# Order of the down projection around a 256-wide chunk in two feed-forward networks

**Profile.** One profiled execution on the slowest core, in us unless ns is written; L12 is line 12 of the kernel. 1 busy time (PEld: TensorE's weight loads), 2 busy tenths in 40 slices (PEclk: granted clock), 3 DMA queues, 4 the chain that ended last, 5 costly groups with the idle time before them and its releaser, 6 DMA issues.

```text
span 2107.8 us, 33796 instructions
## 1 busy us (share of the span) xinstructions
PE 2071.2 (98%) x13712; PEld 1723.4 (82%) x13712; DVE 1047.8 (50%) x1861; ACT 818.4 (39%) x1665; POOL 945.1 (45%) x734
## 2 busy tenths in 40 slices
PE   8999999999999999999999999999999998999998
PEld 7878888778978888778877888888888887888886
DVE  6173565525473465535464554533422645534574
ACT  5424335454423335555422323345423422233244
POOL 4633433232443433232365666543444346576533
PEclk9999999999999999999999999999999999999999
DMA  7522223122222223122233323342233133233322
GB/s 248 177 66 81 78 68 100 41 80 81 81 82 70 88 68 94 47 78 73 81 109 111 99 81 100 110 135 81 66 114 100 60 100 100 100 120 100 100 70 90
DMA packets 98685, 196.69 MB, mean 93 GB/s; under 512 B 3681, under 2 KB 12257, under 8 KB 98145
## 3 DMA queue, kind: packets, MB, share of 16 engines
q1 hardware_dynamic: 95072, 183.25, 26.6%
q10 hardware_dynamic: 3456, 11.27, 1.6%
HBM read 192.41 MB, written 2.10 MB: 92 GB/s over the span
## 4 chain that ended last, share of the span: by engine, by line
PE 55%; DVE 3%; ACT 1%; issue 0%; DMA 0%; DVEq 0%; ACTq 0%
PE ps L1038 14%; PE ps L1040 14%; PE ps L1039 14%; PE ps L1066 3%; PE ps L1067 3%; PE ps L1068 3%; PE ps L1179 1%; PE ps L1319 1%; PE ps L1187 0%; PE ps L1196 0%; PE ps L1342 0%; DVE work L1812 0%; PE ps L1362 0%; DVE zl L1807 0%; PE ps L1351 0%
## 5 line engine op out<-in xcount | busy, mean ns | idle before, releaser
L988 POOL TENSOR_TENSOR wl<-raw,wh 128x512 fp32r<-128x512 f32 (+2 forms) x676 | 873.4, 1318 | 1038.5 <-ACT wh L1417 1028.6
L1417 ACT CAST wh<-raw 128x512 fp32r<-128x512 f32 (+2 forms) x692 | 378.5, 604 | 622.4 <-PE ps L1040 436.3
L1038 PE MATMUL ps<-xh,wh 128*128 128x512 f32 (+1 forms) x1376 | 515.0, 374 | 6.7 <-DVE work L1910 5.5
L1040 PE MATMUL ps<-xh,wl 128*128 128x512 f32 (+1 forms) x1376 | 509.5, 370 | 0.0
L1039 PE MATMUL ps<-xl,wh 128*128 128x512 f32 (+1 forms) x1376 | 509.1, 370 | 0.0
L1038 PEld LDWEIGHTS ps<-xh,wh 128*128 128x128 f32 x1376 | 259.7, 189 | 53.0 <-DVE work L1910 6.3
L1040 PEld LDWEIGHTS ps<-xh,wl 128*128 128x128 f32 x1376 | 259.5, 189 | 44.5
L1039 PEld LDWEIGHTS ps<-xl,wh 128*128 128x128 f32 x1376 | 259.7, 189 | 42.2
L1038 PE MATMUL ps<-wh,xh 128*128 128x512 f32 (+1 forms) x608 | 239.0, 393 | 0.2 <-issue 0.2
L1039 PE MATMUL ps<-wl,xh 128*128 128x512 f32 (+1 forms) x608 | 234.3, 385 | 0.0
L1040 PE MATMUL ps<-wh,xl 128*128 128x512 f32 (+1 forms) x608 | 234.3, 385 | 0.0
(11 more groups left out here) (296 smaller groups left out, 2985.0 us busy)
## 6 DMA issues: line engine op xcount, KB each, us to landing
raw<-w_in SPq DMA_DIRECT2D x58, 1024.0 KB, 5.2
raw<-w_out SPq DMA_DIRECT2D x20, 1024.0 KB, 5.0
raw<-f1g SPq DMA_DIRECT2D x10, 1024.0 KB, 5.2
raw<-f1u SPq DMA_DIRECT2D x10, 1024.0 KB, 5.1
raw<-f1d SPq DMA_DIRECT2D x10, 1024.0 KB, 5.1
raw<-f2g SPq DMA_DIRECT2D x10, 1024.0 KB, 5.1
raw<-f2u SPq DMA_DIRECT2D x10, 1024.0 KB, 5.1
raw<-f2d SPq DMA_DIRECT2D x10, 1024.0 KB, 5.0
```

Of the source, the lines that this page charges most:

```text
L988: pool.tensor_tensor(wl[s], source(u, k), wh[s].bitcast(F32), ALU.subtract).then_inc(low_done, 1)
L1038: pe.matmul(o, still[0], move[0], start=k0 + k == 0, stop=False)
L1040: mm = pe.matmul(o, still[1], move[0], start=False, stop=k0 + k == b.ktiles - 1)
L1417: act.copy(wh[:, v % 3, k, 0:width], source(v, k)).then_inc(high_done, 1)
```

**Starting point.**

| what | value |
|---|---|
| time, median of 3 runs (lowest, highest) | 2108.47 us (2107.33, 2111.15) |
| the profiled execution: its time, its span | 2109.61 us, 2107.8 us |
| PE busy, mean granted clock | 2071.2 us (98%), 0.997 |
| DVE, ACT, POOL busy | 1047.8, 818.4, 945.1 us |
| POOL, a low part of 128 x 512 | 1318 ns mean |
| weights of the down projection, issue to landing | 5.1 us |
| DVE reads of the seven products of chunk 0, spacing in the steady part (six matmuls each) | 1.36 us |
| u0 ends, g1 ends on PE, first network | about 1063.3 us, 1074.2 us |

**Reference program.**

```python
def swiglu(x, w_gate, w_up, w_down):
    return (jax.nn.silu(x @ w_gate) * (x @ w_up)) @ w_down
...
        f = swiglu(rms_norm(h, ffn1_pre_g[i]), ffn1_w_gate[i], ffn1_w_up[i], ffn1_w_down[i])
        h = h + 0.5 * rms_norm(f, ffn1_post_g[i])
        m = hybrid_mixer(...)
        h = h + rms_norm(m, mix_post_g[i])
        f = swiglu(rms_norm(h, ffn2_pre_g[i]), ffn2_w_gate[i], ffn2_w_up[i], ffn2_w_down[i])
```

**Change tried.** The down projection of chunk 0 and its weight sums move behind the gate of chunk 1 and behind its up projection, so the order is g0, u0, g1, weight sums 0, u1, d0, weight sums 1, g2, d1, u2. From there on nothing is reordered. As the activations of chunk 1 are now split while those of chunk 0 are still in use, the seven half-size activation parts of the 256-wide chunk have buffers of their own (`few_h`, `few_l`), laid over three tensors of the first block.

```diff
-        causal = sb("causal", [P, SEQ])
-        rope_table, v_n = sb("rope_table", [P, 2, SEQ]), sb("v_n", [P, T, 512])
+        with (nc.sbuf_tensor("causal", [P, SEQ], F32) as causal, nc.sbuf_tensor("rope_table", [P, 2, SEQ], F32) as rope_table,
+              nc.sbuf_tensor("v_n", [P, T, 512], F32) as v_n):
+            pass
+
+        few_h, few_l = sb("few_h", [P, 7, 256], F32R), sb("few_l", [P, 7, 256], F32R)
...
-            last, seven = len(chunks) - 1, None
+            last = len(chunks) - 1
+            sevens_of = [Seven(w_cols(wd, c, width // P, 0, D), width // P, i == 0) for i, (c, width) in enumerate(chunks[:-1])]
             for i, (c, width) in enumerate(chunks):
                 add(Block(w_cols(wg, 0, KD, c, width), KD, width, "tr", "x", "silu", "act", SG, banks=width // P))
-                if i:
-                    add(Part(seven, 0, 1, 2) if i == last else seven)
+                if i == 1:
+
+                    add(Sums(sevens_of[0]))
+                elif i:
+                    add(Part(sevens_of[i - 1], 0, 1, 2) if i == last else sevens_of[i - 1])
                 add(Block(w_cols(wu, 0, KD, c, width), KD, width, "tr", "x", "times_gate", "dve", i == last,
                           banks=width // P))
...
-                if i < last:
-                    seven = Seven(w_cols(wd, c, width // P, 0, D), width // P, i == 0)
-                    add(Sums(seven))
+                if i == 1:
+                    add(sevens_of[0])
+                if 0 < i < last:
+                    add(Sums(sevens_of[i]))
...
         def half_parts(s, h):
 
+            if h == 1:
+                return [t[:, s:s + 1, :] for t in (few_h, few_l)]
             return [t[:, s % 4, 0:256 * h].rearrange("p (k t) -> p k t", t=256) for t in ((yh, yl) if s > 2 else (zh, zl))]
```

More of the change, by code:

```diff
@@ L655, in ffn @@
                 if i == last:
-                    add(Part(seven, 3))
+                    add(Part(sevens_of[i - 1], 3))
                 if i == 0:
                     load_gains(*gains)
-                if i < last:
-                    seven = Seven(w_cols(wd, c, width // P, 0, D), width // P, i == 0)
-                    add(Sums(seven))
+                if i == 1:
+                    add(sevens_of[0])
+                if 0 < i < last:
+                    add(Sums(sevens_of[i]))
             c, width = chunks[last]
```

**Effect.** The edit cost 0.53% of the run time.

The changed kernel takes 2120.44 us (median of six runs, 2119.11 to 2122.74), the kernel before 2109.81 us beside it (six runs, 2107.33 to 2112.81). The ratio is 1.0053 with a 95% interval of 1.0042 to 1.0064: slower by about 11 us. The profiled execution has a span of 2117.3 us against 2107.8, and a mean granted clock of 0.994 against 0.997.

A forecast was written before the change was run, and what follows sets the result against it. TensorE was taken as 98% busy, so only its waits could move the time. New waits and low clock of 22 us minus 15 us removed gave 7 us slower, rounded down a little: 2114.5 us, range 2106 to 2120.

The forecast's parts named there:

- the two old waits: TensorE in each network: 2.9 us in d0 for VectorE's first read, 2.8 us at g2; about 7 us each with clock, removed.
- the low clock: TensorE's clock at 0.50 for about 2.9 us after the first wait in d0, some 1.5 us more for each network.
- a new and larger wait: TensorE in d0, after four pieces: VectorE splits all of chunk 1 before reading the first product; about 9.5 us per network.
- The end of the splits: VectorE finishing chunk 1's splits, slowed by GpSimd, ahead of its first read of d0: put near 1099 us.
- the new term: TensorE's added time in d0: about 9.5 us of wait and 1.5 us of low clock, 11 us per network, 22 in all.
- The way to the other side: GpSimd disturbs chunk 1's splits little, they end near 1092, wait 2 us, kernel 2098 us; faster by over 0.2%: chance 0.18.
- Late weights: d0's raw weights load late, delaying sums and low parts: with splits moved, waits stay 5 us or more, kernel 2105 or more.
- The new buffers: Buffers for the 256-wide chunk's activations cost time by where they lie: up to the whole 10 us loss, 2115 to 2120 us.

**Why the prediction was right in its way and wrong in its size.**

(g, u and d are gate, up and down of a chunk: d0 is the down projection of chunk 0, u1 the up projection of chunk 1, the 256-wide one.)

**The main cause.** The changed kernel is 0.53% slower (2120.44 against 2109.81 us) because VectorE, which works strictly in its order, now has the splits of the 256-wide chunk (the sums, casts and subtractions that make the high and low parts of its activations) standing ahead of its first reads of d0's products, and TensorE may not add a third product to a bank before the first has been read. TensorE stands still 11.2 us in one network and 11.7 us in the other. With the same instructions, but the splits behind those reads, both waits vanished and the kernel took 2095.27 us, 0.69% less than before; with thirteen of the eighteen operations of the splits moved the waits were 3.7 and 3.4 us and the time 2104.55 us.

**That the two old waits go** was right. TensorE's 5.8 us on VectorE's reads in d0 and 5.5 us at g2 are gone from the trace. They were sized, with the low clock behind them, at 15 us in all. The low clock was put at 2.9 us for each network. In the first network of the kernel before it was at 0.50 all through 1081.5 to 1084 us, and the means of the windows on either side, 0.85 and 0.97, add 0.75 and 0.15 us of it, so 3.4 us:

```profile
1079.00:1081.50 2.50, 0.78 (x2) 0.72 (x3) 1.57 (x3) 2.50 (x6) 2.50 (x3) 0.85 0.65 200
1084.00:1086.50 2.50, 2.50 (x12) 2.05 (x11) 1.03 (x2) 0.00 (x0) 2.50 (x3) 0.97 0.00 0
```

It was 3.4 us too behind the first wait in the second network (a mean of 0.66 from 1745 to 1750 us), and about 3.4 us once more there, behind the wait at g2, which the prediction did not count (0.71 from 1775 to 1780 us and 0.95 over the next 5 us). So the whole was nearer 16.4 us: 11.3 us of waits and about 5.1 us of clock (half of three times 3.4 us).

**That a new and larger wait comes, and where,** was right in its mechanism: raw weights of d0 late, four weight sums, then all splits ahead of the first read, stretched by GpSimd. The end of the splits was put near 1099 us, and the first read started at 1099.12. That the two agree so closely is luck, as two errors cancelled. The queue was to begin near 1084.5 us and began at 1083.19, because the raw weights landed at 1077.57 and not at 1079 (from 1079 on, four sums of 1.21 us would in fact end at 1083.8). And it was to last 14.5 us and lasted 15.9.

**The step that failed is the size of the new term:** "a wait of about 9.5 us, and 1.5 us of low clock, 11 us for each network". The wait measured 11.2 and 11.7 us. Its end was right, by that luck, and its start was wrong: u1 was taken to end at 1085 and the first four pieces of d0 at 1090.5, and TensorE ran dry at 1088.7. In the kernel before, the ends of u0 and g1 had been read as 1063.3 and 1074.2 us, though VectorE's last read of u0 starts at 1061.35 and the first matmul of d0, behind g1, at 1072.04; each later TensorE time carried these two microseconds. The low clock cost about 2.2 us in the first network (half speed from 1099.9 to about 1104.3) and 1.4 in the second. The new term so comes to 22.9 plus 3.6, 26.5 us where 22 was said; with 16.4 taken off, 10.1 us slower where 7 was said. Between the two profiled executions the span grew by 9.5 us and between the medians by 10.6, so this sum holds to about a microsecond, no closer. Two smaller parts of the miss lie outside the sum. One microsecond had been rounded off it for splits that might run undisturbed, and the kernel before, taken at 2108.47 us from three runs, has a median of 2109.81 in six. The forecast was 2114.5 us, and the measured 2120.44 us lies 0.4 us above the upper end of the range, 2120.

**The way to the other side,** that GpSimd disturbs the splits little and that the kernel takes 2098 us, describes what did not happen. With GpSimd nearly idle during d0 (low parts of its weights on 8 of 512 columns) the reads began 6.7 us behind u1's first product in place of 15.9, the waits were 3.6 us in all in place of 22.9, and the kernel took 2100.26 us in one run. So its price was about right, and the contention that decides between the two sides was in the rows: 7.4 us between two products before, and 6.9 after.

**Two rivals fell, one of them in part.** Late weights alone are not the cause: the sums of d0 waited 4.5 us for their DMA in the changed kernel and 4.68 us in the one with the splits moved, where TensorE did not wait in d0 at all. They may still be part of the size. VectorE took u1's first product at 1083.19 us, right behind the weight sums, when u1 was already at its end; in the kernel before, it took it 5.3 us ahead of that end. An estimate from these times is that the weight sums held the queue up by some 5 us, and no run separates what that added to the wait. The new buffers: alone, in the old order, they gave a ratio of 1.0011 (0.9998 to 1.0025), with the old waits in place.

**What to carry to other kernels.**

When a stage moves, list for every engine what now stands ahead of the instruction that frees the next buffer. Here the splits for d1, which starts only when d0 and g2 are through (about 19 and 22 us of TensorE), stood ahead of a read that TensorE needed within 6 us of starting d0, and it was enough to turn a gain of 0.7% into a loss of 0.5%. Price a VectorE queue by its durations while GpSimd runs, not by its idle ones: the two differed by a factor of 3.5 to 5 on most of the 128 x 256 tiles, and by 2.4 over the whole queue (15.9 us against 6.7), since GpSimd ran out of work before its end. And when a wait is the difference of two times, take both from instructions in the trace.

**What the runs showed of the hardware.**

- Most VectorE operations from SBUF to SBUF were stretched by GpSimd's stream to about the length of one GpSimd instruction, whatever their own length: casts of 0.28 us and subtractions of 0.41 us, 128 x 256, took 1.3 to 1.5 us, beside GpSimd instructions of 1.3 to 1.5 us. The operations that read PSUM kept their 0.68 us amid the same stream. The Trainium skill, "SBUF — State Buffer", section "SBUF: two separate sides", describes a port pair that the two engines share: where a VectorE operation has two inputs in SBUF or runs in a two-port mode, the engine that starts first holds the pair for its whole instruction and the other blocks. The traces agree: with GpSimd nearly idle the same casts and subtractions took 0.28 and 0.42 us.
- A VectorE instruction can last far longer than one of GpSimd's. In the kernel with the splits moved, one cast of 128 x 256 lasted 5.63 us, from 1104.72 to 1110.35, and ended just behind a run of ten GpSimd instructions (1097.65 to 1110.20), of 1.26 us each. In the second network of the same kernel the first cast took 3.10 us, to 1764.98, and a run of eight GpSimd instructions ended at 1764.83. Why these casts did not get in between GpSimd's instructions sooner, as others did, was not tried.
- TensorE's clock was at 0.50, the lower of its two levels, when it went on after waits of 11 us, and stayed so for about 4.4 us in the first network and 2.8 in the second, and for about 3.4 us after a wait of 2.9 us in the kernel before. Half of that is lost, 2.2, 1.4 and 1.7 us: a wait four times as long did not cost more in the same measure. And not every wait lowered the clock: in the kernel before, the clock stayed at 1.00 behind the 2.8 us at g2 in the first network, and was at 0.50 behind the 2.7 us at g2 in the second.
